# RWKV-7 recurrence: inverse kept transposed, turned on VectorE, and chunk products taken in 64x64 blocks

**Trace summary.** One profiled execution on the slowest core, in us unless ns is written; L12 is line 12 of the kernel. 1 busy time (PEld: TensorE's weight loads), 2 busy tenths in 40 slices (PEclk: granted clock), 3 DMA queues, 4 the chain that ended last, 5 costly groups with the idle time before them and its releaser, 6 DMA issues.

```text
span 2809.2 us, 59165 instructions
## 1 busy us (share of the span) xinstructions
PE 2701.7 (96%) x24713; PEld 2559.4 (91%) x24713; DVE 1598.3 (57%) x2393; ACT 1143.2 (41%) x1628; POOL 143.4 (5%) x211
## 2 busy tenths in 40 slices
PE   7989999999999989999999999978999999999997
PEld 6978888888878889999999999967999999999997
DVE  7876777777775564444444444486444444444446
ACT  4564454454452353333333333345333333333334
POOL 1000111110100110000000000000000000000000
PEclk9999999999999999999999999989999999999999
DMA  8522222222223565565566654533565456555553
GB/s 230 149 80 61 76 65 65 73 66 64 73 85 88 165 166 165 164 165 148 165 184 167 166 167 141 166 124 86 166 167 164 140 166 189 164 164 164 148 165 96
DMA packets 707061, 379.59 MB, mean 135 GB/s; under 512 B 16023, under 2 KB 699191, under 8 KB 706711
## 3 DMA queue, kind: packets, MB, share of 16 engines
q1 hardware_dynamic: 701040, 363.54, 46.0%
q0 software_dynamic: 5792, 13.34, 2.0%
q10 hardware_dynamic: 70, 0.39, 0.1%
HBM read 367.39 MB, written 10.62 MB: 135 GB/s over the span
## 4 chain that ended last, share of the span: by engine, by line
PE 84%; DVE 11%; ACT 3%; issue 2%; DMA 0%; DVEq 0%; SPq 0%; POOL 0%; ACTq 0%
PE PS L711 24%; PE PS L712 23%; PE PS L713 23%; PE PS L861 4%; DVE WL L1693 2%; ACT WH L1264 1%; PE PS L913 1%; DVE TM L1837 1%; DVE TM L1825 1%; DVE PL L1795 1%; DVE TM L1701 1%; DVE ML L1708 1%; PE PS L985 1%; PE PS L885 1%; PE PS L728 0%
## 5 line engine op out<-in xcount | busy, mean ns | idle before, releaser
L1693 DVE TENSOR_TENSOR WL<-RAW,WH 128x2048 fp32r<-128x2048 f32 (+1 forms) x325 | 658.8, 2027 | 763.5 <-ACT WH L1264 763.5
L711 PE MATMUL PS<-MH,WH 128*128 128x288 f32 (+1 forms) x3152 | 933.2, 296 | 24.8 <-DVE ML L2077 11.1
L712 PE MATMUL PS<-ML,WH 128*128 128x288 f32 (+1 forms) x3152 | 934.8, 297 | 0.0
L713 PE MATMUL PS<-MH,WL 128*128 128x288 f32 (+1 forms) x3152 | 933.8, 296 | 0.0
L1264 ACT ACTIVATE WH<-RAW 128x2048 fp32r<-128x2048 f32 (+1 forms) x325 | 553.4, 1703 | 822.0 <-PE PS L713 807.7
L711 PEld LDWEIGHTS PS<-MH,WH 128*128 128x128 f32 (+1 forms) x3152 | 596.4, 189 | 30.9 <-issue 19.5
L712 PEld LDWEIGHTS PS<-ML,WH 128*128 128x128 f32 (+1 forms) x3152 | 596.6, 189 | 0.2
L713 PEld LDWEIGHTS PS<-MH,WL 128*128 128x128 f32 (+1 forms) x3152 | 596.1, 189 | 0.0
L712 PE MATMUL PS<-HL,WH 128*128 128x288 f32 x1408 | 415.3, 295 | 0.0
L713 PE MATMUL PS<-HH,WL 128*128 128x288 f32 x1408 | 415.0, 295 | 0.0
L711 PE MATMUL PS<-HH,WH 128*128 128x288 f32 x1408 | 413.4, 294 | 0.0
(11 more groups left out here) (324 smaller groups left out, 2909.4 us busy)
## 6 DMA issues: line engine op xcount, KB each, us to landing
RAW<-in_ffn_w_in SPq DMA_DIRECT2D x176, 1024.0 KB, 5.7
RAW<-in_ffn_w_down SPq DMA_DIRECT2D x128, 704.0 KB, 4.7
RAW<-in_rw_wr SPq DMA_DIRECT2D x16, 1024.0 KB, 5.9
PR<-in_rw_wk SPq DMA_DIRECT2D x64, 256.0 KB, 2.8
PR<-in_rw_wv SPq DMA_DIRECT2D x64, 256.0 KB, 3.0
PR<-in_rw_wo SPq DMA_DIRECT2D x64, 256.0 KB, 3.2
S0N<-in_state_wkv POOLq DMA_DIRECT2D x64, 64.0 KB, 2.4
out<-SOS POOLq DMA_DIRECT2D x64, 64.0 KB, 2.2
```

The source lines that it names most:

```text
L711: pe.matmul(out, wh, xh, start=first, stop=False)
L712: pe.matmul(out, wh, xl, start=False, stop=False)
L713: return pe.matmul(out, wl, xh, start=False, stop=last)
L1693: dve.tensor_tensor(WL[0:rows, j % 2, 0:n], RAW[0:rows, j, 0:n], WH[0:rows, j % 2, 0:n].bitcast(F32), ALU.subtract).then_inc(lo_ready, 1)
```

**Timings so far.**

| | before |
|---|---|
| median of 3 runs | 2808.06 us (2807.6 to 2808.61) |
| profiled execution, its span | 2809.2 us |
| TensorE (PE) busy in the span | 2701.7 us, 96% |
| VectorE (DVE) busy in the span | 1598.3 us, 57% |
| ScalarE (ACT) busy in the span | 1143.2 us, 41% |
| chain that ended last, share of PE | 84% |
| PE busy in 560.00 to 630.00 us, clock | 69.31 of 70.00 us, 1.00 |
| line 985, MR with TOK, four products, start to next start | 1.04 us |
| VectorE, 128x512 from PSUM (line 1925), mean | 0.69 us |
| VectorE, reciprocal of 128x288 (line 1837), mean | 1.95 us |

**Computes.**

```python
def _wkv_step(S, inp):
    r_t, w_t, k_t, v_t, a_t, b_t = inp
    Sa = jnp.einsum('bhvk,bhk->bhv', S, a_t)
    S = S * w_t[:, :, None, :] + Sa[..., None] * b_t[:, :, None, :] + v_t[..., None] * k_t[:, :, None, :]
    y = jnp.einsum('bhvk,bhk->bhv', S, r_t)
    return S, y
...
    S_last, ys = lax.scan(_wkv_step, wkv_prev.astype(f32), xs)
...
```

**Change tried.** T's plain copy is no longer computed by products: each level adds only the transposed one, and VectorE's transpose writes the other from it (`turned`), in blocks of 32 by 32. The first turn takes the place of TensorE's products with IDC and of ScalarE's copy out of PSUM. The products of a chunk with itself are taken in 64x64 blocks (one with B, one with K as weights, in BK side by side, 128 columns each) instead of 128 tokens against 128; MR becomes KA and KR. The new tokens become a fifth block of LT, TT and XL, and their small products go by `per_head`. ORDER and TAIL stay as they are; the phase that held the step `two` stays as an empty one on TensorE. Beside this, features of the new tokens are moved to 64 rows in the same way, and the state's last transpose and its store are laid out by head.

```diff
...
+                def per_head(bank, col, lhs, rhs):
+
+                    for q in hr:
+                        x = rhs(q)
+                        n = x.shape[1] * (x.shape[2] if len(x.shape) > 2 else 1)
+                        ins = pe.matmul(bank[q, col:col + n], lhs(q), x, start=True, stop=True)
+                    return ins
...
                     await_step(z.act, "tok", i)
-                    for t in range(2):
-                        for h in range(2):
-                            ts = slice(t * P, (t + 1) * P)
-                            pe.matmul((PA, PB)[h][:, ts], z.BF[hr[h], ts], z.AR[hr[h], 1, ts], start=True, stop=True)
-                    for t in range(2):
-                        for h in range(2):
-                            for r in range(2):
-                                cs = slice(t * P + r * CH, t * P + (r + 1) * CH)
-                                pe.matmul((PA, PB)[h][hr[r], 256 + t * CH:256 + (t + 1) * CH], z.BF[hr[h], cs],
-                                          z.AR[hr[h], 0, cs], start=True, stop=True)
-                    for h in range(2):
-                        for y, f in ((0, z.BF), (1, z.KF)):
-                            pe.matmul(PA[h * HN + 32 * y:h * HN + 32 * y + 32, 384:448], f[hr[h], SEQ:T],
-                                      z.AR[hr[h], :, SEQ:T], start=True, stop=True)
-                    def key_products(bank, h):
-                        for t in range(2):
-                            ins = pe.matmul(bank[:, t * 256:(t + 1) * 256], z.KF[hr[h], t * P:(t + 1) * P],
-                                            z.AR[hr[h], :, t * P:(t + 1) * P], start=True, stop=True)
-                        return ins
-
-                    z.pe.done(key_products(PC, 0), "prod")
-                    yield
-
-                    await_step(z.dve, "two", i)
-                    blockwise(PB, 0, lambda q, u: z.TT[q, 1, u, :], lambda q, u: IDC[q, :])
-                    for h in range(2):
-                        pe.matmul(PB[lo32(h), 256:256 + NS], z.STT[lo32(h), :], IDS[lo32(h), :], start=True, stop=True)
-                    z.pe.done(key_products(PA, 1), "two")
+                    for f in range(2):
+                        for t, h, r in blocks:
+                            at, c = t * P + r * CH, f * 256 + t * P
+                            ins = pe.matmul((PA, PB)[h][hr[r], c:c + P], z.BK[hr[h], f * z.KF_AT + at:f * z.KF_AT + at + CH],
+                                            z.AR[hr[h], :, at:at + CH], start=True, stop=True)
+                        if f == 0:
+                            per_head(PC, 0, lambda q: z.BK[q, SEQ:SEQ + 2 * NS], lambda q: z.AR[q, :, SEQ:T])
+                    z.pe.done(ins, "prod")
+                    yield
                     yield
                 for lv in LEVELS[part]:
 
+                    await_step(z.dve, f"turn{lv - 1}" if lv else "turn", i)
+                    ins = blockwise(PC, 0, lambda q, u: z.LT[q, u, :], lambda q, u: z.TT[q, 0, u, :])
+
                     if lv == 0:
-                        await_step(z.dve, "masks", i)
-                    await_step(*((z.act, "two", i) if lv == 0 else (z.dve, f"t{lv - 1}", i)))
-                    ins = blockwise(PC, 0, lambda q, u: z.LT[q, u, :], lambda q, u: z.TT[q, 0, u, :])
-
-                    if lv == 0:
-                        for h in range(2):
-                            ins = pe.matmul(PA[lo32(h), 64:64 + NS], z.SM[lo32(h), 0:NS], z.STI[lo32(h), :],
-                                            start=True, stop=True)
+                        ins = per_head(PC, 256, lambda q: z.LT[q, 4, :], lambda q: z.TT[q, 0, 4, :])
...
+                    if lv == 0:
+                        await_step(z.dve, "masks", i)
                     await_step(z.dve, f"x{lv}", i)
-                    if lv < 4:
-                        ins = blockwise(PB, 0, lambda q, u: z.TT[q, 1, u, :], lambda q, u: z.XL[q, u, :])
-                    ins = blockwise(PB, 256, lambda q, u: z.XL[q, u, :], lambda q, u: z.TT[q, 1, u, :])
+                    ins = blockwise(PB, 0, lambda q, u: z.XL[q, u, :], lambda q, u: z.TT[q, 1, u, :])
                     if lv == 0:
-                        for h in range(2):
-                            ins = pe.matmul(PA[lo32(h), 96:96 + NS], z.SXL[lo32(h), :], z.STT[lo32(h), :],
-                                            start=True, stop=True)
+                        ins = per_head(PB, 256, lambda q: z.XL[q, 4, :], lambda q: z.TT[q, 1, 4, :])
...
                     if lv == 4:
 
-                        for t in range(2):
-                            for h in range(2):
-                                u = 2 * t + h
-                                ins = pe.matmul(PC[:, 256 + u * HN:256 + (u + 1) * HN], z.MR[:, t, h, 0:P], z.TOK[:, t, 3, hr[h]],
-                                                start=True, stop=True)
+                        ins = blockwise(PC, 256, lambda q, u: z.KA[q, u, :], lambda q, u: z.TOK[q, u // 2, 3, hr[u % 2]])
...
+                per_head(PA, 256, lambda q: z.TS[q, 2, :], lambda q: z.LT[q, 4, 32:64])
...
-                for h in range(2):
-                    pe.matmul(PA[hr[h], 0:128], z.TOK[:, 0, 3, hr[h]], z.MR[:, 0, h, P:2 * P], start=True,
-                              stop=False)
+                for t in range(2):
+                    for h in range(2):
+                        pe.matmul(PA[hr[h], t * P:(t + 1) * P], z.TOK[:, t, 3, hr[h]], z.KR[:, t, h, :], start=t == 0,
+                                  stop=False)
...
-                    await_step(z.pe, "two")
-                    act.activation(flat(z.TT[:, 0, :, :]), PB[:, 0:256], ACT.Copy)
-                    for h in range(2):
-                        q = slice(h * HN, h * HN + 32)
-                        ins = act.activation(z.STI[q, :], PB[q, 256:256 + NS], ACT.Copy)
-                    z.act.done(ins, "two")
...
+                def turned(n):
+
+                    return dve.transpose(z.TT[:, 0, 0:n, :].rearrange("p u t -> p (u t)"),
+                                         z.TT[:, 1, 0:n, :].rearrange("p u t -> p (u t)"))
...
-                    for h in range(2):
-                        dve.tensor_tensor(z.LT[:, h:4:2, :], (PA, PB)[h][:, 256:384].rearrange("p (t s) -> p t s", t=2),
-                                          bcast(M_CHUNK, 2), ALU.mult)
-                    link(dve.tensor_tensor(z.SM[:, :], PA[:, 384:448], MS_PROD, ALU.mult), "sm")
-                    link(dve.tensor_tensor(z.TT[:, 1, :, :], z.LT[:, :, :], bcast(M_ONE, 4), ALU.mult), "tit")
-                    link(dve.tensor_tensor(z.STT[:, :], z.SM[:, 0:NS], MS_ONE, ALU.mult), "stt")
-                    dve.tensor_tensor(z.TT[:, 1, :, :], z.TT[:, 1, :, :], bcast(IDC, 4), ALU.add)
-                    for h in range(2):
-                        dve.tensor_tensor(z.RB[:, :, h, :], (PA, PB)[h][:, 0:256].rearrange("p (t s) -> p t s", t=2),
-                                          bcast(M_PROD[:, P:2 * P], 2), ALU.mult)
-                    z.dve.done(dve.tensor_tensor(z.STT[:, :], z.STT[:, :], IDS, ALU.add), "two")
-                    for h in range(2):
-                        if h:
-                            await_step(z.pe, "two")
-                        ins = dve.tensor_tensor(z.MR[:, :, h, :], (PC, PA)[h][:, :].rearrange("p (t n) -> p t n", t=2),
-                                                bcast(M_PROD, 2), ALU.mult)
-                    z.dve.done(ins, "masks")
+                    def products(f, h, n):
+
+                        return (PA, PB)[h][:, 256 * f:256 * (f + 1)].rearrange("p (t n s) -> p t n s", t=2, n=2)[:, :, n, :]
+
+                    def strict(to, f, h):
+
+                        return dve.tensor_tensor(to[:, h:4:2, :], products(f, h, 0), bcast(M_CHUNK, 2), ALU.mult)
+
+                    def diagonal(to, f, h):
+
+                        four = [P, 2, 2, CH]
+                        return dve.tensor_tensor(to[:, :, h, :].rearrange("p t (j s) -> p t j s", j=2),
+                                                 products(f, h, 1).unsqueeze(2).broadcast_to(four),
+                                                 M_INCL.rearrange("p (j s) -> p j s", j=2).unsqueeze(1).broadcast_to(four),
+                                                 ALU.mult)
+
+                    strict(z.LT, 0, 0)
+                    strict(z.LT, 0, 1)
+                    z.dve.done(dve.tensor_tensor(z.LT[:, 4, :], PC[:, 0:64], MS_PROD, ALU.mult), "sm")
+                    strict(z.KA, 1, 0)
+                    await_step(z.dve, "sm")
+                    z.dve.done(dve.tensor_tensor(z.TT[:, 1, :, :], z.LT[:, :, :], bcast(M_ONE, 5), ALU.mult), "tit")
+                    strict(z.KA, 1, 1)
+                    await_step(z.dve, "tit")
+                    z.dve.done(dve.tensor_tensor(z.TT[:, 1, :, :], z.TT[:, 1, :, :], bcast(IDC, 5), ALU.add), "ti")
+                    diagonal(z.RB, 0, 0)
+                    await_step(z.dve, "ti")
```

(172 more changed lines are left out.)

4 lines of the change are left out of this document (removed).

**Effect.** New time over old: 0.965, so faster.

The changed kernel takes 2712.4 us (median, 2709.54 to 2712.83) against 2808.34 us beside it: a ratio of 0.965, 95% interval 0.9631 to 0.9669, 96 us faster. The profiled executions differ by 101 us (2809.2 and 2708.0 us). The forecast was 2742 us, 2718 to 2772: the direction was right, the gain larger than the range allowed.

What follows compares the result with a forecast made beforehand. TensorE was taken to set the pace: about 5.3 us less work per pair, 85 us over 16 pairs, less 19 us of waits, wins 66 us, giving 2742 us, 8 in 10 between 2718 and 2772 us.

Steps and rivals of the forecast that it cites:

- second set of products at four levels: TensorE, per pair: four levels each lose one set of eight 64x64 products, 0.51 us a set, 2.0 us won.
- the chunk products and the turn by TensorE (`prod`, `two`): TensorE, per pair: step `two` goes, 1.84 us won; `prod` falls from 2.34 to an estimated 1.7 us, 0.6 us won.
- MR to KA: TensorE, per pair: the MR products of line 985 shrink from 1.04 us to one set of 0.51 us.
- everything else: TensorE, per pair: the many small products of the new tokens give some 0.3 us.
- more waiting of TensorE: TensorE waits about 1.2 us per pair, 19 us in all, with VectorE about 85% busy in a fixed order.
- TensorE sets the pace, and what it drops is won 16 times: TensorE is busy 39.10 of 39.49 us per pair; dropped work is won for each of 16 pairs if VectorE keeps up.
- The new chunk products take 1.7 us: Step `prod` afterwards: sixteen 64x64 products of 128 columns and two small ones, estimated from eight of 64 columns taking 0.51 us.
- Beyond the three named steps only the small products of the new tokens give something, some 0.3 us: TensorE, per pair: besides level sets, `two` with `prod`, and MR, only the new tokens' small products gain, some 0.3 us.
- VectorE's work stays near 29 us and the pair shrinks to 34 us, 85% busy, so TensorE waits 1.2 us more: VectorE, per pair: five turns cost 2.2 us; halved additions give back 1.1 us, dropped small instructions about 1.5 us.
- the strongest way to end slower: Turns take nearly 2 us each, VectorE needs about 38 us per pair, time about 2830 us; chance of slower 0.04.

**Why the time fell, and why by more than forecast.**

The main cause: in the recurrence TensorE is busy nearly all the time (99% of a period before, 97% after), and the change takes 7.03 us of its 41.51 us of work per pair away. The period of a pair falls from 41.90 to 35.53 us, 16 times 6.37 us. Shorter waits cannot be the gain: TensorE idled for only 0.39 us of a period before, and it idles for 1.05 us after. Three runs show that TensorE's products are what is paid for. In the kernel before, with only the plain copies of T at four levels turned on VectorE rather than computed, the time fell by 25 us (2784.2 against 2809.3 us). In the changed kernel, with those products put back and VectorE as busy as without them, it rose by 23 us (2735.8 against 2712.4 us), and TensorE's added work of 1.79 us per pair was found again in the period (1.75 us). And with nothing but the order of the chunk products changed, their step took 1.36 us longer and the period 1.24 us.

So the turning at the levels is about a quarter of the gain. The other three quarters, 4.6 to 4.8 us per pair by difference, belong to the rest of the change: the chunk products in 64x64 blocks, the first turn and the new tokens' fifth block, with what was laid out anew beside them. These parts were not run apart from each other; how the gain divides among them is read from the timelines.

The steps of the forecast, from the timelines over one period (start to next start, us per pair):

| step | forecast gain | measured gain |
|---|---|---|
| second set of products at four levels | 2.0 | 2.3 (all five `t` steps, XL times T: 4.88 to 2.57) |
| the chunk products and the turn by TensorE (`prod`, `two`) | 2.5 | 3.0 (4.18 to 1.15) |
| MR to KA | 0.5 | 0.5 (1.04 to 0.56) |
| everything else | 0.3 | 1.2 (the remainder) |
| more waiting of TensorE | -1.2 | -0.66 |
| sum | 4.1 | 6.4 |

In the two runs of the level products alone TensorE's work differed by 1.8 to 1.85 us per pair, so the 2.3 us of the first row hold some 0.5 us that come only with the rest of the change.

**TensorE sets the pace, and what it drops is won 16 times.** Right: the mechanism was as forecast. What failed are sizes: above all, two terms of the dropped work were too small and the term for waiting too large.

**The new chunk products take 1.7 us.** Wrong, and a mis-sized term: they take 1.15 us. The estimate scaled the level's sets of eight 64-column products, which use two of the four 64x64 quarters of the array in turn (0.51 us per set); twice as many products of twice the width would be 1.02 us by their count and 2.04 us by their columns, and 1.7 us lies between. The new products change the quarter with every product and use all four, and the sixteen take 1.05 us, about 65 ns each, as little as one of the narrower ones. With the sixteen only put in another order, four of one quarter behind each other, the step took 2.51 us in place of 1.15 and the kernel 2729.6 us in place of 2712.4. That order also writes one PSUM bank eight times in a row rather than twice, which was not run apart. The Trainium skill, page "TensorEngine Tiling (Array Packing)", section "Tiling Modes", says that an array split into 64x64 tiles has four independent ones that can load and multiply in parallel. The trace agrees, with a factor of 2.3 for these products (2.43 to 1.05 us without the two small ones) and not of four.

**Beyond the three named steps only the small products of the new tokens give something, some 0.3 us.** Wrong, the largest miss: all that is outside the named steps gave 1.2 us. By the same count the small products of the new tokens did give about 0.3 us (2.2 to 1.9 us, those of `prod` and `two` left out), as forecast. The rest was put at nothing. About 0.3 us comes from the pair's last products, with RB and with KR, which the change issues four at a time in place of two (1.64 to 1.30 us in all). Those with RB, before and then after:

```profile
635.66 0.44 PE L1040 MATMUL PS<-RB,U 128*64 128x128 f32 x4
636.03 0.68 PE L861 MATMUL PS<-TT,LT 64*64 64x64 f32 x16
```

```profile
509.00 0.66 PE L1004 MATMUL PS<-RB,U 128*64 128x128 f32 x8
509.59 0.40 PE L708 MATMUL PS<-MH,PH 128*128 128x288 f32 x1
```

Two took 0.37 us, twice in a pair, and four take 0.59 us. The last 0.6 us or so lies almost all in steps whose products did not change, such as the `x` steps (LT times T) and the products with U. A 64x64 step next to other 64x64 work is cheaper: eight level products take 0.47 us in the changed kernel when 64x64 products stand on both sides and 0.61 us between full-array products. The Trainium skill says on the same page, under "Key Properties", that changing the tiling mode drains the engine; the rows are of that sign, but no run here separated this from the other small terms.

**VectorE's work stays near 29 us and the pair shrinks to 34 us, 85% busy, so TensorE waits 1.2 us more.** Half right. VectorE is 29.81 us busy in 35.53 us, 84%, but the wait grew by only 0.66 us. A turn took 0.44 us for 128x256 and 0.50 us for 128x320, about as the forecast had sized it (0.42 us), so what the forecast named as the strongest way to end slower, turns at the reciprocal's pace of nearly 2 us, did not come. That danger was also priced too high: by the forecast's own terms five such turns bring VectorE to about 36 us per pair (28.81, less 1.1 and 1.5, plus five times 1.95), and the 38 us it named leave out what VectorE gives back. With each turn done twice the kernel took 2721.7 us: of 1.69 us more VectorE time per pair 0.56 us reached the period. So at 84% busy and in a fixed order VectorE still has slack at most of the turns. The period of 39.4 us that the forecast started from was a misreading (41.90 us, with VectorE 30.76 us busy in it). It did not enter the sum of removed work, only VectorE's share, and that this share came out nearly right is luck: both its work and the period had been put too low.

**The errors went the same way.** The removed work was put 1.7 us per pair too low (5.3 against 7.0) and the waits 0.5 us too high. Both are cautious. Times 16 they are 36 us by the rows of one period, where the forecast missed the median by 30 us; the larger part is the removed work.

**What to carry to other kernels.**

Where one engine is busy 99% of a stretch, a scaled row of another shape does not price its new work, because order and neighbours count: the same sixteen 64x64 products took 1.05 or 2.43 us by their order alone. Order 64x64 products so that each goes to another quarter of the array than the one ahead of it. Price also the steps that change only their grouping or their neighbours: here they gave 0.9 us per pair that the forecast had put at nothing. A transpose that stays within 32x32 blocks, here because T's blocks have at most 32 rows whenever it is turned, can move from the full engine to one with slack at about the price of an elementwise pass (440 and 417 ns).

**What the hardware showed that was not expected.**

- Sixteen fp32 products of 64x64 by 128 columns: 1.05 us when the quarter of the array changes with each, 2.43 us when four of one quarter follow each other; the latter is still 0.15 us per product.
- The eight products of a level step take 0.47 us between other 64x64 products and 0.61 us between full-array ones.
- VectorE's fp32 transpose takes 440 ns for 128x256 and 497 ns for 128x320, an addition of 128x256 that reads PSUM 417 ns.
